# Last layer of a two-layer decoder trunk: ScalarE held two units ahead, unsplit units moved, low rows added first

## The diff under test

ACT gets the limit `end + LAST_ACT` (two units) on how far ahead it splits in the last feed-forward layer, and DVE's leads go from 5 to 2 and from 7 to 6. The unsplit units at places 9, 17, 25 and 33 of this layer move to 11, 19, 27 and 35, and the stream's last unit becomes unsplit too; for it PE reads the float32 hidden values that lie in `square_tok`. As an unsplit product writes only the high rows, the low rows of the last half are complete one unit earlier, and ACT takes them then. DVE adds the low rows first and the high rows last.

```diff
-PAIR_LEAD = 5
-LAST_LEAD = 7
+LAST_ACT = 2
+PAIR_LEAD = LAST_ACT
+LAST_LEAD = 6

-WHOLE |= {U_FFN[2] + u for u in (1, 3, 4, 9, 17, 25, 33)}
+WHOLE |= {U_FFN[2] + u for u in (1, 3, 4, 11, 19, 27, 35)} | {UNITS - 1}

+            def last_hidden(k):
+                at = (len(CHUNKS) - 1) % 2 * CHUNK // 2 + (k - 4 * (len(CHUNKS) - 1)) * OWN
+                return square_tok[:, 1, at:at + OWN]

 # pair_units(..., whole=normed, last_k=None)
-                        done = whole_product(ps[0:OWN, bank, 0:width], k, OWN, u, j % per_unit, width, False, False)
+                        done = whole_product(ps[0:OWN, bank, 0:width], whole(k), u, j % per_unit, width, False,
+                                             False, k > last_k)
-                        done = pe.matmul(dst, both, lo, start=False, stop=k == n_k - 1)
+                        done = pe.matmul(dst, both, lo, start=False, stop=k == last_k)

 # PE, last_ffn
-                    u = pair_units(GATE_BANKS[c % 2], gs_pairs, u, (0, NB), NB, width)
+                    last_k = NB - 3 if u + NB * width // UNIT - 1 in WHOLE else None
+                    u = pair_units(GATE_BANKS[c % 2], gs_pairs, u, (0, NB), NB, width, last_k=last_k)
...
-                pair_units(RES_BANKS[1], hs_pairs, u, (0, FT), FT)
+                pair_units(RES_BANKS[1], hs_pairs, u, (0, FT), FT, whole=last_hidden, last_k=FT - 3)

 # ACT, last_ffn
-                        ahead(end - LAG)
+                        ahead(end - LAG, end + LAST_ACT)
...
                             silu(c - 1)
-                            ahead(end)
+                            ahead(end, end + LAST_ACT)
                             round_pairs(c - 1)
                 down = U_FFN[2] + FFN_GU
-                ahead(down + 4 - LAG)
+                ahead(down + 4 - LAG, down + 4 + LAST_ACT)
                 silu(len(CHUNKS) - 1)
-                ahead(down + 4)
+                ahead(down + 4, down + 5 + LAST_ACT)
                 round_pairs(len(CHUNKS) - 1)
                 for n in range(HALVES):
-                    end = turn_end(4, n)
+                    end = turn_end(4, n) - n

 # DVE, last_ffn
-                ahead(UNITS)
                 for n in range(HALVES):
                     half = slice(n * CHUNK, (n + 1) * CHUNK)
+                    ahead(UNITS)
+                    dve.wait_ge(pair_low, n + 1)
+                    then(dve.tensor_tensor(x_tok[0:OWN, half], x_tok[0:OWN, half], act_tok[0:OWN, n, :], ALU.add))
                     dve.wait_ge(w_used, turn_end(4, n))
-                    then(dve.scalar_tensor_tensor(x_tok[0:OWN, half], ps[0:OWN, RES_BANKS[n], :], 0.5,
-                                                  x_tok[0:OWN, half], ALU.mult, ALU.add))
-                    dve.wait_ge(pair_low, n + 1)
-                    dve.tensor_tensor(x_tok[0:OWN, half], x_tok[0:OWN, half], act_tok[0:OWN, n, :],
-                                      ALU.add).then_inc(tok_new, 1)
+                    dve.scalar_tensor_tensor(x_tok[0:OWN, half], ps[0:OWN, RES_BANKS[n], :], 0.5, x_tok[0:OWN, half],
+                                             ALU.mult, ALU.add).then_inc(tok_new, 1)
```

More of the change, by code:

```diff
@@ L522, in wait_unit, with whole_product @@
                     pe.wait_ge(lo_done, split_count[u])
-            def whole_product(dst, k, rows, u, i, width, begin, end):
-                return pe.matmul(dst, g32[:, k, 0:rows], raw_unit(u)[:, i * width:(i + 1) * width], start=begin, stop=end)
+            def whole_product(dst, tokens, u, i, width, begin, end, closed=False):
+                return pe.matmul(dst, tokens, raw_unit(u)[:, i * width:(i + 1) * width], start=begin, stop=end,
+                                 skip_group_check=closed)
             def tile_product(dst, u, i, moving_hi, moving_lo, begin, end):
@@ L540, in row_product, with normed, pair_units @@
                 return pe.matmul(dst, tokens_lo, hi, start=False, stop=end)
-            def pair_units(bank, tokens, u, ks, n_k, width=CHUNK):
+            def normed(k):
+                return g32[:, k, 0:OWN]
+            def last_hidden(k):
+                at = (len(CHUNKS) - 1) % 2 * CHUNK // 2 + (k - 4 * (len(CHUNKS) - 1)) * OWN
+                return square_tok[:, 1, at:at + OWN]
+            def pair_units(bank, tokens, u, ks, n_k, width=CHUNK, whole=normed, last_k=None):
                 per_unit = UNIT // width
+                last_k = n_k - 1 if last_k is None else last_k
                 dst = ps[:, bank, 0:width]
@@ L570, in row_units @@
                     if u in WHOLE:
-                        done = whole_product(dst, k, rows, u, j % per_unit, width, begin, end)
+                        done = whole_product(dst, g32[:, k, 0:rows], u, j % per_unit, width, begin, end)
                     else:
```

## The program it belongs to

```python
def swiglu(h, w_gate, w_up, w_down):
    return (jax.nn.silu(h @ w_gate) * (h @ w_up)) @ w_down

for l in range(2):
    x = x + 0.5 * swiglu(rms_norm(x, ffn1_norm[l]), ffn1_w_gate[l], ffn1_w_up[l], ffn1_w_down[l])
    h = rms_norm(x, mix_norm[l])
    x = x + (even_mixer(h, ...) if l % 2 == 0 else odd_mixer(h, ...))
    x = x + 0.5 * swiglu(rms_norm(x, ffn2_norm[l]), ffn2_w_gate[l], ffn2_w_up[l], ffn2_w_down[l])
```

## Where the time went without the edit

| | |
|---|---|
| median of 2 runs | 792.1 us (791.21 and 793.0) |
| the profiled execution | 791.19 us, span 789.4 us (slowest core; cores 785.2 to 789.4) |
| PE / PEld busy | 770.5 us (98%) / 565.9 us (72%) |
| DVE busy | 529.2 us (67%) |
| ACT busy | 414.6 us (53%) |
| read from HBM | 170.59 MB, 216 GB/s over the span |

### Its profile

One profiled execution on the slowest core, in us unless ns is written; L12 is line 12 of the kernel. 1 busy time (PEld: TensorE's weight loads), 2 busy tenths in 40 slices (PEclk: granted clock), 3 DMA queues, 4 the chain that ended last, 5 costly groups with the idle time before them and its releaser, 6 DMA issues.

```text
span 789.4 us, 9146 instructions; the slowest of 8 cores (785.2 to 789.4 us)
## 1 busy us (share of the span) xinstructions
PE 770.5 (98%) x3508; PEld 565.9 (72%) x3508; DVE 529.2 (67%) x602; ACT 414.6 (53%) x523; POOL 49.1 (6%) x52
## 2 busy tenths in 40 slices
PE   8999999999999999999999999999999999999977
PEld 7888888888888888888876555675566655557754
DVE  4565454553544636446667798898898888888778
ACT  5441231322322222225565697776877777668775
POOL 2500000000000000003250110000100010000000
PEclk9999999999999999999999999999999999999998
DMA  8994232223323233231467599999999999999995
GB/s 247 339 331 131 98 94 102 85 102 107 100 87 102 84 107 107 81 107 54 153 199 224 180 318 339 313 338 317 340 331 331 335 325 337 321 341 329 332 331 187
DMA packets 48193, 171.47 MB, mean 217 GB/s; under 512 B 5759, under 2 KB 6098, under 8 KB 48148
## 3 DMA queue, kind: packets, MB, share of 16 engines
q1 hardware_dynamic: 47860, 170.57, 65.8%
q10 hardware_dynamic: 288, 0.30, 0.3%
HBM read 170.59 MB, written 0.26 MB: 216 GB/s over the span
## 4 chain that ended last, share of the span: by engine, by line
PE 83%; DMA 8%; DVE 5%; ACT 2%; issue 1%; POOL 0%; ACTq 0%; DVEq 0%; POOLq 0%
PE ps L531 15%; PE ps L532 15%; PE ps L533 15%; PE ps L538 11%; PE ps L539 11%; PE ps L540 11%; DMA raw<-stream 7%; PE ps L526 2%; DMA x<-x_in 1%; DVE split_more L1263 1%; DVE wlo L1263 1%; PE ps L555 1%; DVE gx L1271 1%; ACT gx L984 1%; DVE x L1336 1%
## 5 line engine op out<-in xcount | busy, mean ns | idle before, releaser
L929 ACT ACTIVATE whi<-raw 128x1024 fp32r<-128x1024 f32 x169 | 175.6, 1056 | 250.3 <-PE ps L533 225.1
L1263 DVE TENSOR_TENSOR wlo<-raw,whi 128x1024 fp32r<-128x1024 f32 x169 | 206.2, 1240 | 20.8 <-ACT whi L929 20.5
L531 PE MATMUL ps<-gx,whi 128*128 128x512 f32 x348 | 135.9, 391 | 0.0
L533 PE MATMUL ps<-gx,wlo 128*128 128x512 f32 x348 | 135.4, 389 | 0.0
L532 PE MATMUL ps<-gx,whi 128*128 128x512 f32 x348 | 135.4, 389 | 0.0
L1263 DVE TENSOR_TENSOR split_more<-raw,split_more 128x1024 fp32r<-128x1024 f32 x64 | 76.3, 1217 | 2.1 <-ACT split_more L929 2.0
L531 PEld LDWEIGHTS ps<-gx,whi 128*128 128x128 f32 x348 | 65.3, 188 | 13.8 <-issue 0.2
L533 PEld LDWEIGHTS ps<-gx,wlo 128*128 128x128 f32 x348 | 65.3, 188 | 13.7
L532 PEld LDWEIGHTS ps<-gx,whi 128*128 128x128 f32 x348 | 65.3, 188 | 13.6 <-issue 0.2
L929 ACT ACTIVATE split_more<-raw 128x1024 fp32r<-128x1024 f32 x64 | 66.1, 1052 | 6.6 <-PE ps L540 4.4
L531 PE MATMUL ps<-h,whi 128*128 128x512 f32 x176 | 68.5, 389 | 0.0
(11 more groups left out here) (220 smaller groups left out, 1233.6 us busy)
## 6 DMA issues: line engine op xcount, KB each, us to landing
raw<-stream SPq DMA_DIRECT2D x241, 512.0 KB, 16.0
raw_more<-stream SPq DMA_DIRECT2D x78, 512.0 KB, 18.6
x<-x_in SPq DMA_DIRECT2D x3, 512.0 KB, 13.7
raw<-stream SPq DMA_DIRECT2D x2, 256.0 KB, 5.7
x<-x_in ACTq DMA_DIRECT2D x1, 256.0 KB, 7.3
x<-x_in SPq DMA_DIRECT2D x1, 256.0 KB, 8.7
pool_w<-w_pool SPq DMA_DIRECT2D x1, 256.0 KB
out<-x_tok SPq DMA_DIRECT2D x2, 128.0 KB, 2.3
```

Source lines behind the costliest of these rows:

```text
L531: pe.matmul(dst, hi, moving_hi, start=begin, stop=False)
L533: return pe.matmul(dst, lo, moving_hi, start=False, stop=end)
L929: act.activation(split_unit(u)[0], raw_unit(u), ACT.Copy).then_inc(hi_done, 1)
L1263: dve.tensor_tensor(lo, raw_unit(u), hi, ALU.subtract).then_inc(lo_done, 1)
```

## Forecast, written ahead of the run

The prediction took the last layer to be bound by the weight stream, with holds and moved units at 0 us. Gains of 0.3 us at the end and 0.2 us for output gave 792.1 - 0.5 = 791.6 us, range 790.2 to 793.2.

## Timing with the edit

The edit cost 1.1% of the run time.

The changed kernel is slower: 805.33 us median of 13 runs (lowest 800.42) against 793.64 us median of 10 (lowest 791.21) for the kernel before. The ratio is 1.0112, 95% interval [1.0090, 1.0134], which is about 9 us. The medians are further apart than that because they also hold runs in which one die had a lower granted clock, which the ratio leaves out. The forecast was 791.6 us, in a range of 790.2 to 793.2.

What follows compares the result with a forecast made beforehand.

Steps and rivals of the forecast that it cites:

- The weight stream sets the time and not an engine: Last layer: 16 DMA engines 1.00 and 0.96 busy at 327 to 328 GB/s; holding ACT and VectorE back costs 0 us.
- The stretch at 700 us: Profile stretch of the kernel before, in the last layer, cited with the one at 760 us for DMA engines 1.00 busy.
- They only shift short engine waits that lie behind full queues: Last layer: the holds and the moved unsplit units can't bring the last unit in sooner; put at 0 us.
- The place of the unsplit units, put at 0 us: Last layer: moving the unsplit units by two places only shifts short engine waits; 0 us.
- The strongest way to the other side: Held-back ACT and VectorE free raw-ring slots late, queue runs dry, two 1.6 us units lost: about 795 us; over 2% slower 0.01.
- The end, put at 0.3 us: After the last landing: PE ends 0.4 us later, but one 0.68 us addition remains instead of two; 786.4 against 786.7.
- The 0.2 us for the earlier output of the first half: At the kernel's end: the first half's output goes out sooner, a further gain of perhaps 0.2 us.

## Review

### Why the prediction was wrong

The forecast was a gain of 0.5 us, and the kernel lost about 9 us (ratio 1.0112, interval 1.0090 to 1.0134). The main cause is that ACT and DVE may be only two units ahead of PE in the last feed-forward layer. With this limit at five units (and DVE's last lead at its old 7), and everything else of the change left in, the kernel took 791.00 us against 790.39 for the one before (ratio 1.0003, interval 0.9991 to 1.0015); with no limit on ACT and DVE's old leads of 5 and 7, ratio 1.0007 (0.9995 to 1.0019). A chunk below is the stretch of eight units from one unsplit unit of gate and up to the next; between them PE also adds the high and low halves of the chunk before.

- **"The weight stream sets the time and not an engine", so holding the engines back costs 0 us: this step failed.** Its first half was true of the end of the kernel before. A kernel with only its end changed, whose cores came to the last layer 13 to 18 us late, with weights waiting for them, needed 74.5 us from the products that spread the norm factor, near the start of the layer, to the last addition. The kernel before needed 82.5 to 84.2 us at the usual hour. That was a slack of 8 to 10 us, and not an endless one. Under the two-unit limits core 4 needed 92.8 us: 18.3 more than 74.5, of which 9.7 was slack in the kernel before (84.2 us on that core), and 8.6 us were left to lose. A full DMA says that the stream is the limit now; it doesn't say how much slower the engines may get. The stretch at 700 us that the step rests on had the DMA engines at 1.00, but also PE busy for all of its 20 us and DVE for 18.1. The sum that was left out: a chunk takes 8 x 1.59 = 12.7 us to stream (an estimate, from 0.52 MB a unit at about 330 GB/s), and the engines did it in 10.3. Under the limits they need 13.9, more than the stream. Over the five gaps between the addings of halves, core 4 took 62.3 us where it had taken 47.7, which is 14.6 more. Behind the last of them it took 23.5 us in place of 29.5, as it no longer had to wait for weights.
- **"They only shift short engine waits that lie behind full queues": wrong in kind.** The waits lay on the path that sets the time: from 700 us to the end no transfer is on the chain that ended last, and PE, ACT and DVE wait for one another in turn. DVE is 8.88 us busy and 5.00 us idle in the 13.89 us of a chunk. PE's 1.9 us for the unsplit unit and 1.8 us for the adding of halves need no split units, and that is when DVE has to work ahead. With a lead of two it stops 3.2 us for silu (this alone makes a chunk 11.9 us), and as ACT has stopped at the same line, it waits 1.4 us more for the next rounded unit (with both, 13.9).
- **The place of the unsplit units, put at 0 us: right without the limits, wrong with them.** At the new places with the limits off a chunk takes 10.2 us, as it did at the old ones (10.3). Under the limits it takes 13.9 us at the new places and 13.1 us with them put back, so the move adds 0.8 us to a chunk.
- **The strongest way to the other side named the right part of the change and the wrong mechanism.** It had raw slots freed late and the DMA queue running dry. The DMA share stayed at 1.00 to 1.01 through the chunks and up to 780 us on the core of the profile, and the stream ended no later: on core 4 the share was 0.09 from 780 to 782 us in the kernel before, and 0.05 from 778 to 780 us in the changed one. What grew is the time behind its end: weights lay in SBUF, unsplit, and on the core of the profile DVE was still 18.9 of 20 us busy after 780 us, when the DMA share was 0.12.
- **The end, put at 0.3 us: at most 0.06 of it came.** From the last but one unit's start to the last addition's end it is 3.85 us, against 3.91 on core 1 and 3.85 on core 4 of the kernel before; with the limit at five units, where weights arrived to the end as before, it is 3.84 on core 6. The unsplit unit starts 1.13 us after the one before it, not 1.03, takes 1.93 us, not 1.86, and the addition starts 0.11 us later and not 0.04. The 0.2 us for the earlier output of the first half didn't come: the span ends 2.66 us after the last addition, and did so after 2.69 before. The times of the two kernels with the limit at five or off can't decide it, as their intervals are 1 us wide to either side.

The Trainium skill, Perfetto Trace Analysis, section Identifying the Most-Contended Engine, takes the engine with the highest occupancy, or for DMA the HBM utilization, as the one to work on. By that rule it was the DMA here both before and after, with 315 to 342 GB/s in the chunks of cores 1, 4 and 5. The rows agree only for the kernel before, where transfers make up most of the chain from 716 us on; in the changed one no transfer is on it, and DVE, which stands on it, is at 64% occupancy (8.88 of 13.89 us). The same page, section Optimization Strategy, says that the same gap coming back again and again on the engine that should be saturated can mean that there are too few buffers. The trace agrees that there is such a gap, of 3.2 and 1.4 us in each chunk; here it is not a lack of buffers but a limit in the order of instructions that keeps free ones unused, as a limit of five with the same buffers removes it.

The prediction read ACT's idle time (14 to 15 of 20 us busy) as room. It was room only as long as the idle time lay in waits for weights and not in front of a step that PE needs.

### What to carry to other kernels

Where a stream is the limit, work out for one period of the loop what the stream needs and what each engine needs with its waits (here 12.7 against 10.3 us, and the change asked for 13.9). Added up to the end of the stream, that difference, less what lies unused in SBUF at the start, is roughly all that a change of order may cost: here 8 to 10 us for the layer, and the change asked for 18. A limit on how far a producer may run ahead must cover the time from the consumer's restart to the next delivery: here PE takes up split units again at 715.81 and the next one is ready at 719.59, 3.8 us later, since silu, the multiplication and then 2.3 us of rounding and subtracting come first, and a reserve of two units lasts PE about 2.1 us. Two engines in a row that are held at the same line pay twice, since the second also waits for the first to start again (1.7 us a chunk for DVE's lead, 2.0 more for ACT's limit).

### What the runs showed of the hardware

A lower granted TensorE clock in the middle, on cores 4 to 7 of the first chip, moved the end by much less than the middle. In the kernel with the limits off these cores had a mean granted clock of 0.97 from 400 to 500 us and 0.93 to 0.94 from 500 to 700 us, and their DMA engines moved as much as in the kernel before (309 against 310 GB/s from 400 to 700 us, core 4). Cores 4, 6 and 7 came to the last layer 13 to 15 us late and made up 8 to 10 us of it there, for the weights had gone on arriving meanwhile: they made the last addition at 788.2 to 791.3 us, against 782.5 to 786.6 us in the kernel before at the usual clock.
